# A mixer's short convolution on 32x32 tiles of the array, and a decay broadcast by DMA

## The diff under test

- Channels are permuted in the weights, in the convolution's weights and state, and (undone on the host) in the outputs, so that projection tile j holds, in its rows 32m to 32m+31, 32 channels of the convolution's tile m.
- The prompt's convolution is 64 matmuls of 32 rows by 32 columns, 512 tokens each, in place of 16 of 128 by 128: row strip m goes to bank m, tile j to its column strip j. All four banks are taken first (three dense, one narrow), and there is one signal behind the last. The diagonals for it (`DGs`, 32 wide, two buffers) are small; the wide `DG` is still built, for the samples, in s = 1 only.
- The samples' convolution is 64 matmuls of 128 rows by 32 columns in place of 16 of 128 by 128.
- `y_sum` of the unit before stands behind the convolution and no longer ahead of it; `proj` 5 stands directly behind `proj` 4; on VectorE `y_inside` moves to the end of a turn, on GpSimd `gate_y` ahead of `diag`.
- For s = 0 the factor exp(a_cs) of `y_off` is no longer a matmul with a selecting matrix and an exponential per unit: ScalarE takes the exponential once per part, it is stored to DRAM, and two DMAs a unit load it back, each head's row broadcast to 64 partitions.
- A group's weights come as two loads of 512 and 256 columns, before as four of 256, 256, 128 and 128. The scratch memory of the software DMA queue is set to 8192.

```diff
-        p['xz', g] = [('w_in', 0, 8, 2048 + 256 * g, 256, 0, 0), ('w_in', 0, 8, 256 * g, 256, 0, 256)]
-        p['bc', g] = [('w_in', 0, 8, 4096 + 128 * g, 128, 0, 0), ('w_in', 0, 8, 5120 + 128 * g, 128, 0, 128)]
+        p['cv', g] = [('w_in', 0, 8, 2048 + 512 * g, 512, 0, 0)]
+        p['z', g] = [('w_in', 0, 8, 256 * g, 256, 0, 0)]
...
     def conv(un):
-        u, n = un.u, un.n
-        for j in range(4):
-            p = k.take(pe, ('conv', u, j), k.dense)
-            pe.wait_ge(act_done, ('pre', u, j))
-            pe.wait_ge(pool_done, ('DG', un.sb.s, un.g))
-            for tap in range(4):
-                i = mm(p[:, 0:n], k.DG[:, tap * 4 + j, :], k.pre16[:, j, tap:tap + n], tap == 0, tap == 3)
-            i.then_inc(mm_done.up(('conv', u, j)), 1)
+        u, n, dg = un.u, un.n, k.DGs[un.g % 2]
+        ps = [k.take(pe, ('conv', u, m), k.dense if m < 3 else k.narrow) for m in range(4)]
+        pe.wait_ge(pool_done, ('DG', un.sb.s, un.g))
+        for tap in range(4):
+            for j in range(4):
+                pe.wait_ge(act_done, ('pre', u, j))
+                for m in range(4):
+                    rows = slice(32 * m, 32 * m + 32)
+                    i = mm(ps[m][32 * j:32 * j + 32, 0:n], dg[rows, tap * 4 + j, :], k.pre16[rows, j, tap:tap + n], tap == 0, tap == 3)
+        i.then_inc(mm_done.up(*[('conv', u, m) for m in range(4)]), 1)
...
     def conv_s(un):
...
-        for j in range(4):
-            seqs = k.pre16_s[:, j, :].rearrange("p (b t) -> p b t", t=11)
+        pe.wait_ge(pool_done, ('DGF', un.g))
+        seqs = [k.pre16_s[:, j, :].rearrange("p (b t) -> p b t", t=11) for j in range(4)]
+        for m in range(4):
             for tap in range(4):
-                i = mm(p[:, j * 128:(j + 1) * 128], k.DG[:, tap * 4 + j, :], seqs[:, :, tap:tap + 8], tap == 0, tap == 3)
+                for j in range(4):
+                    i = mm(p[32 * j:32 * j + 32, m * 128:(m + 1) * 128], k.DG[:, tap * 4 + j, 32 * m:32 * m + 32], seqs[j][:, :, tap:tap + 8], tap == 0, tap == 3)
...
-            if u1:
+            if u1 and sb.s:
                 decay_pair(u1, (0, 1))
...
             if un:
-                proj(un, (4,))
+                proj(un, (4, 5))
+            if s0:
+                proj(s0, (4, 5))
             if un and i:
                 decay(un, (0, 1))
-            if un:
-                proj(un, (5,))
-            if s0:
-                proj(s0, (4, 5))
...
-            if u1:
-                y_sum(u1)
             if un:
                 conv(un)
             if s0:
                 conv_s(s0)
+            if u1:
+                y_sum(u1)
...
+            act.wait_ge(k.ea_out, (0, part.c0 - 4))
+        e.activation(k.ea[0:32, 0:n], k.acs[0:32, 0:n], AF.Exp).then_inc(act_done.up(('ea', c)), 1)
...
     def diag(sb, g):
-        b = (sb.s, g - 1, 1) if g else ((0, 7, 1) if sb.s else None)
+        b = (sb.s, g - 2, 1) if g >= 2 else ((0, 6 + g, 1) if sb.s else None)
...
+        e.tensor_tensor(k.DGs[g % 2][:, :, :], k.id32[:, :].unsqueeze(1).to_broadcast([128, 16, 32]), k.vec[:, col:col + 16].unsqueeze(2).to_broadcast([128, 16, 32]), ALU.mult).then_inc(
+            pool_done.up(('DG', sb.s, g)), 1)
...
+    def ea_store(part):
+        sp.wait_ge(act_done, ('ea', (0, part.c0)))
+        e.dma_start(out=k.eascr[:, part.lo:part.lo + part.n], in_=k.ea[0:32, 0:part.n]).then_inc(k.ea_out.up((0, part.c0)), 16)
+
+    def epm_load(un):
+        sp.wait_ge(k.ea_out, (0, un.part.c0))
+        if un.i:
+            sp.wait_ge(dve_done, ('yoe', SBS[0].units[un.i - 1].u, 1))
+        else:
+            sp.wait_ge(dve_done, ('xn', 0, 'mix', 1, 7))
+        rows = k.eascr[4 * un.g:4 * un.g + 4, un.lo:un.lo + un.n].rearrange("(j e) t -> e j t", e=2)
+        for ee in range(2):
+            e.dma_start(out=k.epm[64 * ee:64 * ee + 64, :, :], in_=rows[ee].unsqueeze(0).to_broadcast([64, 2, un.n])).then_inc(k.epm_in.up(('epm', un.u)), 16)
...
-    nc = bass.Bass("TRN2", target_bir_lowering=False)
+    nc = bass.Bass("TRN2", target_bir_lowering=False, dynamic_dma_scratch_size=8192)
```

More of the change, by code:

```diff
@@ L111, in slot_plan @@
         for w in PLAN:
-            few = w[0] in ('xz', 'bc', 'v', 'pg', 'so', 'gab', 'po')
+            few = w[0] in ('cv', 'z', 'v', 'pg', 'so', 'gab', 'po')
             slot = turn % 6
@@ L200, in _consts @@
     c['ic16'] = ic.reshape(128, 64)
+    c['id32'] = np.tile(np.eye(32), (4, 1))
     c['rowsel'] = s[:, None] // 8 == np.arange(16)[None, :]
@@ L236, in __init__ @@
         self.hscr = nc.dram_tensor("hscr", [128, 8, NT], F32).ap()
+        self.eascr = nc.dram_tensor("eascr", [32, 1024], F32).ap()
         self.ident_b = sb("ident_b", [128, 128], BF16); self.ident_f = sb("ident_f", [32, 32])
@@ L242, in __init__ @@
         self.sel = sb("sel", [96, 32], BF16)
+        self.id32 = sb("id32", [128, 32], BF16); self.DGs = [sb("DGs%d" % i, [128, 16, 32], BF16) for i in range(2)]
         self.vec = sb("vec", [128, 240]); self.s96 = sb("s96", [96, 2]); self.A96 = sb("A96", [96, 1])
@@ L330, in __init__ @@
         self.s16_in = [count("s16_in%d" % i, 16) for i in range(2)]
+        self.ea_out = count("ea_out", 16); self.epm_in = count("epm_in", 16)
         self.cst0_in = count("cst0_in", 16); self.cst0_out = count("cst0_out", 16)
@@ L441, in proj @@
         for j in js:
-            w, col = (('xz', g), j * 128) if j < 2 else ((('bc', g), (j - 2) * 128) if j < 4 else (('xz', g), 256 + (j - 4) * 128))
+            w, col = (('cv', g), j * 128) if j < 4 else (('z', g), (j - 4) * 128)
             if not un.sample or j % 2 == 0:
@@ L863, in dt_two @@
         e.activation(k.seg[0:96, 0:n], k.seg[0:96, 0:n], AF.Exp).then_inc(act_done.up(('ds', c)), 1)
+        if sb.s:
+            return
+        if part.c0:
+            act.wait_ge(k.ea_out, (0, part.c0 - 4))
+        e.activation(k.ea[0:32, 0:n], k.acs[0:32, 0:n], AF.Exp).then_inc(act_done.up(('ea', c)), 1)
     def dt_three(sb, part):
@@ L890, in pre @@
             if last_tokens(un):
[L891 removed]
+                e.copy(k.ctail[:, 4 * un.g + j, :], p[:, 509:512]).then_inc(act_done.up(('ctail', un.g)), 1)
             e.copy(k.pre16[:, j, 3:3 + n], p[:, 0:n]).then_inc(act_done.up(('pre', u, j), ('out', ('proj', u, j))), 1)
@@ L1052, in mixer @@
                 decay_w(u1)
-                decay_e(u1)
+                if sb.s:
+                    decay_e(u1)
             if s1:
@@ L1299, in y_out @@
             dve.wait_ge(mm_done, ('yo', u, j))
-            dve.wait_ge(act_done, ('epm', u, j))
+            if un.sb.s:
+                dve.wait_ge(act_done, ('epm', u, j))
+            else:
+                dve.wait_ge(k.epm_in, ('epm', u))
             e.tensor_tensor(k.yoe[:, j, 0:n], k.of(('yo', u, j))[:, 0:n], k.epm[:, j, 0:n], ALU.mult).then_inc(dve_done.up(('yoe', u, j), ('out', ('yo', u, j))), 1)
@@ L1541, in mixer @@
                 y_out_s(s2)
+            if u1:
+                y_inside(u1)
     def gated(s, what, mi, t, n, out, done):
@@ L1667, in diag, with diag_s @@
     def diag(sb, g):
-        b = (sb.s, g - 1, 1) if g else ((0, 7, 1) if sb.s else None)
+        b = (sb.s, g - 2, 1) if g >= 2 else ((0, 6 + g, 1) if sb.s else None)
         if b:
             pool.wait_ge(mm_done, ('conv', b, 3))
-        if sb.s and g:
+        col = VC['conv_w'] + g * 16
+        e.tensor_tensor(k.DGs[g % 2][:, :, :], k.id32[:, :].unsqueeze(1).to_broadcast([128, 16, 32]), k.vec[:, col:col + 16].unsqueeze(2).to_broadcast([128, 16, 32]), ALU.mult).then_inc(
+            pool_done.up(('DG', sb.s, g)), 1)
+    def diag_s(g):
+        if g:
             pool.wait_ge(mm_done, ('conv', (1, g - 1, 2)))
@@ L1674, in diag @@
         e.tensor_tensor(k.DG[:, :, :], k.ident_b[:, :].unsqueeze(1).to_broadcast([128, 16, 128]), k.vec[:, col:col + 16].unsqueeze(2).to_broadcast([128, 16, 128]), ALU.mult).then_inc(
-            pool_done.up(('DG', sb.s, g)), 1)
+            pool_done.up(('DGF', g)), 1)
     def tails(un):
@@ L1772, in mixer @@
         s = sb.s
-        load(s, ('xz', 0)); load(s, ('bc', 0))
-        load(s, ('xz', 1)); load(s, ('bc', 1))
+        load(s, ('cv', 0)); load(s, ('z', 0))
+        load(s, ('cv', 1)); load(s, ('z', 1))
         pool.wait_ge(mm_done, ('nsum', s, 'mix', len(sb.ts) - 1))
@@ L1781, in mixer @@
         pool.wait_ge(dve_done, ('xn', s, 'mix', len(sb.ts) - 1, 7))
-        pair_sel(sb, 0)
+        if s:
+            pair_sel(sb, 0)
         if s:
@@ L1794, in mixer @@
                 e.tensor_copy(k.tail16[:, 7, :, :], k.pre16[:, :, 512:515]).then_inc(pool_done.up(('tailsave', (0, 7, 1))), 1)
+            if u2:
+                gate_y(u2)
             if un and un.p == 0 and i:
                 diag(sb, un.g)
-            if u2:
-                gate_y(u2)
+            if s and un and un.p == 0:
+                diag_s(un.g)
             if s1:
@@ L1820, in mixer @@
                 lbm(s0)
-            if un and un.p == 0 and un.g:
+            if s and un and un.p == 0 and un.g:
```

(24 more changed lines are left out.)

9 lines of the change are left out of this document (4 added, 5 removed).

## What the kernel has to compute

```python
z, xbc, dt_raw, v, gates = jnp.split(proj, cuts, axis=-1)
ext = jnp.concatenate([conv0.astype(xbc.dtype), xbc], axis=1)
conv = conv_b + sum(ext[:, k:k + l] * conv_w[k] for k in range(CONV_W))   # CONV_W = 4, 4096 channels
xbc = jax.nn.silu(conv)
xs, Bm, Cm = jnp.split(xbc, [D_INNER, D_INNER + N_GROUPS * D_STATE], axis=-1)
...
a_cs = jnp.cumsum(dt * A, axis=2)                                          # 32 heads, chunks of 128 tokens
y_off = jnp.einsum('bcqgn,cbgrpn->bcqgrp', Cm, h_prev) * jnp.exp(a_cs)[..., None]
y = y_diag + y_off
```

## Baseline

| what | us |
|---|---|
| time, median of 3 | 2384.69 (2383.84 to 2469.92) |
| profiled execution, slowest core | span 2386.5 (2378.2 to 2386.5 over the cores) |
| TensorE busy | 2244.0 (94%) |
| VectorE busy | 1112.0 (47%) |
| ScalarE busy | 973.8 (41%) |
| GpSimd busy | 648.6 (27%) |
| share of TensorE in the chain that ended last | 75% |

### One profiled run, no edit

How to read it: one execution, slowest core, us unless ns; L and a number is a source line. 1 busy time by engine, 2 the same in 40 slices (tenths; PEclk the granted TensorE clock), 3 DMA queues, 4 the chain that set the end, 5 groups by cost and what they waited for, 6 DMA issues and landing times.

```text
span 2386.5 us, 37920 instructions; the slowest of 8 cores (2378.2 to 2386.5 us)
## 1 busy us (share of the span) xinstructions
PE 2244.0 (94%) x13170; PEld 1104.9 (46%) x13170; DVE 1112.0 (47%) x2060; ACT 973.8 (41%) x1729; POOL 648.6 (27%) x668
## 2 busy tenths in 40 slices
PE   6999999998999999999999989999987999999996
PEld 2444444444444444434555445455543555454553
DVE  2111488788722411145221367878887423422134
ACT  3110478888411211144110267787773211311124
POOL 2001146564210000022000127777763100000003
PEclk9999899999999999999999989999998999999998
DMA  9746423353585654667634726788778764443432
GB/s 157 100 64 76 100 28 41 41 54 50 68 115 110 92 79 65 88 137 161 117 53 63 133 54 128 141 162 151 163 160 164 97 122 66 69 71 54 73 45 80
DMA packets 246296, 226.15 MB, mean 95 GB/s; under 512 B 50816, under 2 KB 212576, under 8 KB 245984
## 3 DMA queue, kind: packets, MB, share of 16 engines
q0 software_dynamic: 207248, 139.78, 46.2%
q1 hardware_dynamic: 38864, 83.96, 11.3%
HBM read 323.32 MB, written 40.15 MB: 152 GB/s over the span
## 4 chain that ended last, share of the span: by engine, by line
PE 75%; DVE 12%; issue 5%; ACT 4%; DMA 3%; POOL 1%; SPq 0%; DVEq 0%; ACTq 0%; POOLq 0%
PE bank L364 74%; DVE sb_arena L1382 2%; DVE sb_arena L1406 2%; DMA sb_wsl<-w_gu 1%; DVE sb_xn L1217 1%; DVE sb_arena L1417 1%; ACT sb_arena L897 1%; DVE sb_arena L1324 1%; DMA sb_arena<-xT 1%; DVE sb_arena L1217 1%; ACT sb_arena L892 1%; DVE sb_arena L1293 1%; DVE sb_S L1406 1%; DVE sb_arena L1349 1%; ACT sb_arena L815 1%
## 5 line engine op out<-in xcount | busy, mean ns | idle before, releaser
L364 PE MATMUL bank<-sb_xn,sb_wsl 128*128 128x512 bf16 (+1 forms) x5232 | 1026.8, 352 | 22.6 <-ACT sb_arena L892 9.0
L364 PEld LDWEIGHTS bank<-sb_xn,sb_wsl 128*128 128x128 bf16 x5232 | 473.0, 99 | 533.1 <-issue 57.8
L364 PE MATMUL bank<-sb_arena 128*128 128x512 bf16 (+6 forms) x3432 | 523.0, 304 | 49.3 <-DVE sb_arena L1600 6.9
L364 PE MATMUL bank<-sb_arena,sb_wsl 128*128 128x512 bf16 (+1 forms) x2096 | 405.7, 349 | 1.2 <-DVE sb_arena L1600 1.0
L364 PEld LDWEIGHTS bank<-sb_arena 128*128 128x128 bf16 (+2 forms) x3432 | 256.0, 100 | 283.7 <-issue 85.9
L1227 DVE TENSOR_TENSOR sb_arena<-bank,sb_arena 128x512 bf16<-128x512 f32 (+1 forms) x220 | 134.1, 611 | 479.2 <-PE bank L364 478.6
L836 ACT ACTIVATE sb_arena<-bank 128x512 f32<-128x512 f32 (+1 forms) x220 | 116.9, 533 | 505.0 <-PE bank L364 473.9
L364 PEld LDWEIGHTS bank<-sb_arena,sb_wsl 128*128 128x128 bf16 x2096 | 190.1, 99 | 200.9 <-issue 4.2
L364 PE MATMUL bank<-sb_xn,sb_arena 128*128 128x512 bf16 (+1 forms) x1168 | 226.6, 350 | 1.9 <-DVE sb_xn L1217 1.8
L815 ACT ACTIVATE sb_arena<-sb_arena 128x512 bf16<-128x512 f32 (+1 forms) x200 | 100.4, 556 | 284.2 <-DVE sb_arena L1239 218.1
L1239 DVE SCALAR_TENSOR_TENSOR sb_arena<-bank,sb_arena 128x512 f32<-128x512 f32 (+1 forms) x80 | 48.9, 611 | 244.8 <-PE bank L364 244.8
(11 more groups left out here) (153 smaller groups left out, 1967.6 us busy)
## 6 DMA issues: line engine op xcount, KB each, us to landing
sb_wsl<-w_gu POOLq DMA_DIRECT2D x25, 1024.0 KB, 17.8
sb_wsl<-w_in POOLq DMA_DIRECT2D x48, 512.0 KB, 12.7
sb_arena<-ssm SPq DMA_DIRECT2D x32, 512.0 KB, 7.4
o_ssm_s<-sb_arena SPq DMA_DIRECT2D x32, 512.0 KB, 5.8
sb_arena<-w_gu POOLq DMA_DIRECT2D x13, 1024.0 KB, 15.5
sb_wsl<-w_d POOLq DMA_DIRECT2D x9, 1024.0 KB, 13.9
sb_wsl<-w_in POOLq DMA_DIRECT2D x32, 256.0 KB, 13.1
hscr<-sb_arena SPq DMA_DIRECT2D x4, 2048.0 KB, 10.9
```

The costliest lines, as they stand in the source:

```text
L364: return e.matmul(out, l, r, start=start, stop=stop)
```

## On the chip

Faster: a run takes 1.2% less time than it did.

The changed kernel takes 2358.55 us (2355.68 us the fastest), the kernel before 2387.20 us beside it; the ratio is 0.9883, with a 95% interval of 0.9869 to 0.9897. That is 28 us less of 2385, 1.2%. Both medians are over five executions, and the ratio is taken from the three of each in which no die of the chip ran in its slow state. The profiled execution's slowest core has a span of 2355.9 us, for 2386.5.

The account below looks back on a forecast made before the run. The prediction took TensorE to bound both mixer stages. It summed 36 us saved in the first super-block and 11 us in the second to 47 us, giving 2338 us, range 2312 to 2368.

Parts of the forecast that it names:

- 36 us from the first super-block's mixer: First mixer: 29 us from shorter convolutions plus 7 us from the removed decay matmuls, nearly all on the path.
- The convolution takes 1.7 to 2.1 us, 1.8 us saved: Prompt convolution per unit: 64 tiled matmuls at 27 to 33 ns each, instead of 3.6 us, saving 1.8 us.
- 29 us, nearly all on the path: First super-block: 16 units times 1.8 us saved on the convolution, 29 us, nearly all of it shortening the stage.
- TensorE is busy 328.9 of 340 us in the first mixer: First mixer: TensorE bounds it, busy 328.9 of 340 us, so what leaves it shortens the stage.
- The two decay matmuls, 0.43 us a turn, 7 us: First super-block: the two decay matmuls go, 0.43 us a unit net of drain, 7 us.
- Of 22 us in the second mixer I expect half, 11 us: Second mixer: 29 us less 7 us leaves 22 us; half arrives, given the fourth bank's wait and busy other engines.
- The fourth bank: Slower case: row strips do not overlap, and waiting for all four banks and one signal costs 1.5 us per unit: 2426 us.
- The samples' convolution goes from 1.0 to 1.9 us, 7 us: Second mixer: 16 matmuls in about 1.0 us become 64 in 1.9 us, 8 times, costing 7 us.
- GpSimd's additional work: Second super-block: GpSimd still builds the wide diagonal, 3.6 us, and a small one beside it.

## Looking back

### Why the prediction was right in the total and wrong in the second mixer

The forecast was 2338 us, 47 us less; measured were 28 us less, inside the range of 2312 to 2368. It was a sum of two parts, 36 us from the first super-block's mixer and 11 us from the second's. The first came out at 37.8 us, partly by luck, and the second with the wrong sign.

**The main cause of the measured outcome** is the first mixer: 283.1 to 245.3 us, 37.8 us less, a turn of 16.37 us for 18.64. Undoing the tiles alone gave back 21.9 us of it (267.2 us), so the tiles are worth 21.9 us beside everything else, and the other parts of the change, the broadcast with the new order and the loads, 15.9 us without the tiles. Undoing the broadcast alone gave back 28.6 us (273.9 us). These two losses add to more than the whole gain, since each needs the other: without the broadcast TensorE waits 1.39 us a turn for the fourth bank of the tiled convolution. How much of the 15.9 us is broadcast, and how much the new order and the loads, no run isolates in this mixer. The rest of the outcome is that the same tiles, which take over 2 us a turn off TensorE in the second mixer too, gain nothing there: it went from 385.5 to 395.3 us.

**"The convolution takes 1.7 to 2.1 us, 1.8 us saved":** too little. It takes 1.06 us, 17 ns for each of 64 matmuls, and saves 2.4 us. The estimate came from y's sum, whose two half-width tiles can overlap no more than twofold. The Trainium skill, page "TensorE: Matmul & The Clock Gate", section "Part 3: Packing small matmuls — row/col tiling", states that tiles in rows and columns overlap together and gives 10.6 times for sixteen 32x32 tiles. This trace agrees that they do, and shows more: four rounds of sixteen are done in the time of five wide matmuls of 216 ns, 13 times as fast as 64 of them in a row.

**"29 us, nearly all on the path":** half of it. With only the convolutions put back to wide ones the first mixer's turn was TensorE's alone (17.57 us, without a wait). The tiles take 2.4 us off, and the turn gets 1.2 us shorter. In the other half stand new waits, 0.27 to 0.39 us for VectorE's weighted x and 0.33 us for its states, each with the drain of the last matmul (about 0.15 us), which nothing hides any more. ScalarE is busy 89% and VectorE 86% of that stretch.

**"TensorE is busy 328.9 of 340 us in the first mixer":** this was read from the wrong stretch. 480 to 820 us is mostly not the mixer, which lies at 300 to 583 us. TensorE is at 98% there as well, so the conclusion stood, but ScalarE is at 86% and VectorE at 82%, which the wrong stretch hid (46% and 56%), and waits for VectorE are what took a part of the tiles' gain.

**"The two decay matmuls, 0.43 us a turn, 7 us":** undoing the broadcast alone cost 28.6 us in the first mixer, four times as much. About 20 us of it are the bank wait above, in every turn, and the rest four or five turns in which the granted clock fell (19.5 us for 17.8). The two errors, half a gain and a fourfold one, cancel, and the 36 us came out at 37.8: that is luck.

**"Of 22 us in the second mixer I expect half, 11 us":** this is the step that failed; measured are 9.8 us more time. The prediction discounted by the engines' busy shares, and took the shorter convolution as a saving of which some part must arrive. Two things stood in its place.

The first is that the saving became waiting. TensorE's busy time fell by 38 us in 350, and its waits for VectorE's add of the samples' states rose from 8.1 to 28.7 us, those for ScalarE's reading of the convolution's banks from nothing to 8.9 us. A turn at the full clock took 25.2 us, for 24.9 before. With VectorE's adds cut to a quarter of their columns the second mixer took 16.4 us less with tiles and 7.9 us less without, so VectorE's work sets a part of the turn. At the full clock the tiles were worth 0.1 us a turn with whole adds and 0.5 us with short ones: they pay only as far as the other engine makes room.

The second is that this waiting came with a lower clock, which the prediction did not consider, and with stops of TensorE. The granted clock fell in 5.8 of 13 turns a core, for 2 before, and such a turn took 27.0 us; over 9 us lie there. By the clock alone the mixer can have lost no more than about 7 us, an estimate from the mean granted clock (0.961 for 0.979 in the median core, over 395 and 385 us). Another 4.6 us are stops of TensorE at the samples' 64 matmuls, waiting for nothing that the profile shows; with the samples' convolution wide again they were gone and the second mixer took 389.9 us. With all convolutions wide the clock did not fall after the first turn on six of eight cores, and with the adds shortened it fell in 2.9 turns for 5.8. The fewer waits, the fewer such turns: that makes it likely that the waits bring the clock down, but no run isolates it.

The fourth bank had been named, with 1.5 us a unit, as the strongest way to a slower kernel; in the second mixer the waits for ScalarE's reading are at most 1.0 us each. The Trainium skill, page "TensorEngine Tiling (Array Packing)", section "PSUM Bottleneck", states that tiling speeds up TensorE and not the emptying of its banks, which may become the bottleneck. The trace agrees in part: TensorE waits 8.9 us for ScalarE, which takes 0.69 us a bank, but three times as long for VectorE's adds.

**"The samples' convolution goes from 1.0 to 1.9 us, 7 us":** it did not; six groups take 7.4 us for 7.0 us. The cost came in another way and about as large, as the stops just told. GpSimd's additional work did not matter: with the wide diagonal built in one group alone the second mixer took 393.3 us for 395.3.

**Not settled:** with wide convolutions and everything else as changed the second mixer takes 389.5 us, 4 us more than before, nearly all of it at the full clock (25.3 us a turn for 24.9); which part of order, loads or bank use costs them no run isolates. The 4.5 us that the stretch between the mixers gained were not taken apart; with wide convolutions they are nearly gone (811.7 us for 812.0), so they go with the tiles.

### What to carry to other kernels

Find the stage by a mark in the trace (an operation that stands once a turn) before reading busy shares: a stretch chosen by eye can be the wrong stage and hide the engines that come next. Where an instruction fills several banks at once and signals once, count when the last of them comes free and who takes that bank next; removing that taker can be worth more than the instructions it saves. In a stage in which two engines hand banks to each other, shorten both sides or expect nothing: 38 us off TensorE alone were worth none here, 0.4 us off each of 64 VectorE adds 16 us. And compare the granted clock of the stage before and after: work taken off TensorE that turns into waits can come with a lower clock, and then the stage gets longer.

### What the runs showed of the hardware

**A VectorE add with both inputs in SBUF is held while GpSimd builds the wide diagonal.** In the kernel before, the samples' add of 256 columns (L1324) took seven times as long as when GpSimd was idle; its entry (min, median, max ns), before and then after:

```profile
L1324 DVE TENSOR_TENSOR sb_arena<-sb_arena x8: 424/3114/3118, 1477.4 to 1812.3; 128x256 f32<-128x256 f32 x8
```

```profile
L1340 DVE TENSOR_TENSOR sb_arena<-sb_arena x8: 425/426/426, 1441.4 to 1785.4; 128x256 f32<-128x256 f32 x8
```

Before, it ends just after GpSimd's wide diagonal; the kernel before at 1527 us:

```profile
1527.23 3.61 POOL L1674 TENSOR_TENSOR sb_arena<-sb_ident_b,sb_vec 128x2048 bf16<-128x2048 bf16 x1 [0.81 <-PE bank L364]
1527.30 0.59 DVE L1321 SCALAR_TENSOR_TENSOR sb_arena<-sb_arena,sb_vec,bank 128x128 f32<-128x128 bf16 x2
...
1528.00 3.12 DVE L1324 TENSOR_TENSOR sb_arena<-sb_arena 128x256 f32<-128x256 f32 x1
```

The instruction just ahead of it (L1321), which takes one input from a bank, runs at its usual length under the same GpSimd operation. y's add of 512 columns was held too, seven times in the first mixer: up to 2.94 us for 0.69 before and never above 0.694 us after. On all eight cores of the kernel before, each of the 112 such adds that began while GpSimd built the wide diagonal took 2.80 to 3.12 us, and no other took over 0.70 us, also not the 256 during which a GpSimd operation began. With the diagonals put ahead of the gate again the long ones were back (3.14 us) and the second mixer 15 us longer. The Trainium skill, page "SBUF — State Buffer", section "Who interferes with whom", states that a VectorE instruction with two SBUF inputs contends with a GpSimd instruction that reads SBUF and that the later one is blocked, not slowed; these numbers agree. The gain of the change's new order on GpSimd is in part this, and the prediction had no term for it.

**32x32 tiles run side by side in a kernel with wide matmuls around them:** 64 matmuls of 512 columns in 1.06 us, with no gap in the timeline at either change of tile size. Tiles of 128 rows by 32 columns with 128 columns of data run at 1.2 us for 64, as long as 16 wide ones, but with them TensorE stood 4.6 us a mixer for nothing that the profile shows, and with the 16 wide ones never.

**The granted clock was lower where TensorE had more waits in a busy stage.** In the second mixer it was 0.976 to 0.981 before, with turns of which TensorE is busy 23.2 of 25.4 us, and 0.949 to 0.970 after, with 21.0 of 25.4 us. With y's sum ahead of the tiled convolution, TensorE busy 310 of 400 us in waits of up to 3.7 us, the stretch was at 0.84. What it costs shows in single rows: 16 projection matmuls took 5.00 us where the clock had fallen to 1.2 GHz for a part of them, and 3.6 us otherwise.
